# Three attentions of one kernel: head pairs, normalised weights and plain transposes

## What was changed

- In the dilated and the neighbourhood attention the weights are scaled by the inverse row sums in SBUF, in place, and then turned by plain transposes instead of matmuls against a diagonal matrix. The scaling is done by GpSimd ("G") for items that stand beside units, and by VectorE ("V") or shared between both in bare slots. GpSimd had no work before.
- The negated row maximum comes from the reduction itself, without a second small instruction.
- The neighbourhood attention keeps one bank of PSUM, not two, for its results, and the ring for all else has one more.
- The mla attention takes the same slots: pairs of heads, the score matmuls of the rotary part of two heads one behind the other in two halves of TensorE's rows, values with the result already turned (the second transpose is gone), scaling of the weights by VectorE, and the first slots between the units of the value projection.

```diff
-    def __init__(self, k, tag, items, begin, keys, bufs, groups, alone=(7,)):
+    def __init__(self, k, tag, items, begin, keys, bufs, groups, by):
         self.tag, self.items, self.begin, self.keys, self.groups = tag, items, begin, keys, groups
         self.weights, self.turned, self.k = bufs[0:4], bufs[4:8], k
-        self.slots, self.alone = max(begin) + 4, alone
+        self.slots, self.by = max(begin) + 4, by
 
     def due(self, slot, after):
...
         begin = [9 * hq + (2 * c + t) * (2 if hq < 3 else 1) for hq, c, t in items]
         return Attention(self, "dil", items, begin, [512] * 16, [self.m["tmp"][:, i * 512:(i + 1) * 512] for i in range(8)],
-                         [(hq * 2 + c, t, 2) for hq, c, t in items])
+                         [(hq * 2 + c, t, 2) for hq, c, t in items], ["GG" if hq < 3 else "VG" for hq, _, _ in items])
...
-                         [(c, t, 4) for c, t in items], (6, 7))
+                         [(c, t, 4) for c, t in items],
+                         ["GG" if c < 2 else "VG" if t < 2 else "VV" for c, t in items])
...
+    def mla_attention(self):
+
+        items = [(pair, t) for pair in range(MLA_HEADS // 2) for t in range(2)]
+        return Attention(self, "mla", items, list(range(8)), [512] * 8,
+                         [self.m["tmp"][:, i * 512:(i + 1) * 512] for i in range(8)],
+                         [(pair, t, 2) for pair, t in items], ["VV"] * 8)
 
...
-    def attend(self, tag, items, scores, parts, width, values):
...
     def attend_slot(self, att, slot, scores, values):
         tag = att.tag
         for i in att.due(slot, 0):
...
             n_p = att.keys[i] // P
             for j in range(2):
                 ps = self.bank("turned", tag, i, j)
-                self.q.wait_ge(*self.at("diagonal", tag, i, j))
+                self.q.wait_ge(*self.at("normal", tag, i, j))
                 for c in range(n_p):
-                    self.mm(ps[:, c * P:(c + 1) * P], att.weights[(2 * i + j) % 4][:, c * P:(c + 1) * P],
-                            att.diagonal(i, j), True, True,
-                            *([("full", ("turned", tag, i, j))] if c == n_p - 1 else ()))
+                    self.transpose(ps[:, c * P:(c + 1) * P], att.weights[(2 * i + j) % 4][:, c * P:(c + 1) * P],
+                                   *([("full", ("turned", tag, i, j))] if c == n_p - 1 else ()))
         for i in att.due(slot, 3):
             group, place, places = att.groups[i]
             if place == 0:
-                self.bank("attended", tag, group, alone=att.alone[group % len(att.alone)])
+                self.bank("attended", tag, group, alone=7)
             self.q.wait_ge(*self.at("free", ("turned", tag, i, 0)))
             self.q.wait_ge(*self.at("free", ("turned", tag, i, 1)))
             events = [("values", tag, i)] + ([("full", ("attended", tag, group))] if place == places - 1 else [])
             values(att.items[i], i, self.k.ps("attended", tag, group), place, events)
 
-    def turn_rows(self, tag, n_tiles, n_chunks, last_item):
...
-                self.ring.remove(6)
                 self.ring.remove(7)
...
-        self.value_rows(("mla",), a["mla_w_uv_2"][0], lambda c: (b["ckv_hi"], b["ckv_lo"]), 4)
-        self.q.wait_ge(*self.at("free", ("v", "mla", 512, 3)))
-        self.q.wait_ge(*self.at("kr_done"))
-        self.q.wait_ge(*self.at("qr", MLA_HEADS // 2 - 1))
-
-        def scores(item, ps, event):
-            t, h = item
-            r = (h % 2) * ROPE
-            self.mm(ps[:, 0:n], b["qn"][:, h, t * P:(t + 1) * P], b["kn"][:, h, :], True, False)
-            self.mm(ps[:, 0:n], b["qr"][r:r + ROPE, h // 2, t * P:(t + 1) * P], b["kr"][r:r + ROPE, :],
-                    False, True, event)
-
-        def values(item):
-            h = item[1]
-            return [b["v"][:, c, h * P:(h + 1) * P] for c in range(4)]
-
-        self.attend("mla", self.k.mla_items(), scores, lambda item: 4, P, values)
-        self.turn_rows("mla", 2, DC, ("mla", 15))
+        att = self.k.mla_attention()
+        def scores(item, banks, events):
+            pair, t = item
+            tok = slice(t * P, (t + 1) * P)
+            self.q.wait_ge(*self.at("free", ("uk", 2 * pair + 1)))
+            self.q.wait_ge(*self.at("kr_done"))
+            self.q.wait_ge(*self.at("qr", pair))
+            for j, h in enumerate((2 * pair, 2 * pair + 1)):
+                self.mm(banks[j][:, 0:n], b["qn"][:, h, tok], b["kn"][:, h, :], True, False)
+            for j in range(2):
+                r = slice(j * ROPE, (j + 1) * ROPE)
+                self.mm(banks[j][:, 0:n], b["qr"][r, pair, tok], b["kr"][r, :], False, True, events[j])
+
+        def values(item, i, out, place, events):
+            pair, t = item
+            self.q.wait_ge(*self.at("free", ("v", "mla", 512 * (pair // 2), 3)))
+            for j, h in enumerate((2 * pair, 2 * pair + 1)):
+                for c in range(4):
+                    self.mm(out[:, j * S + t * P:j * S + t * P + P], b["v"][:, c, h * P:(h + 1) * P],
+                            att.turned[(2 * i + j) % 4][:, c * P:(c + 1) * P], c == 0, c == 3,
+                            *(events if c == 3 and j == 1 else ()))
+
+        slots = iter(range(att.slots))
+
+        def attend():
+            self.attend_slot(att, next(slots), scores, values)
+
+        self.ring.remove(7)
+        attend()
+        self.value_rows(("mla",), a["mla_w_uv_2"][0], lambda c: (b["ckv_hi"], b["ckv_lo"]), 4, attend)
+        for slot in slots:
+            self.attend_slot(att, slot, scores, values)
+        self.ring.append(7)
         self.project(("mla_out",), a["mla_w_o_2"][0], D, self.inputs("mla_rows", 0, S), S)
...
+        factor = float((NOPE + ROPE) ** -0.5)
...
-                self.q.e.activation(b["qn"][:, 2 * j + part, :], self.k.ps(*key)[:, 0:S], ACT.Copy).then_inc(
-                    *self.mark("kept", ("free", key)))
+                self.q.e.activation(b["qn"][:, 2 * j + part, :], self.k.ps(*key)[:, 0:S], ACT.Copy,
+                                    scale=factor).then_inc(*self.mark("kept", ("free", key)))
...
+        def attended(pair):
+            out = self.k.ps("attended", "mla", pair)[:, :].rearrange("p (h t) -> p h t", h=2)
+            self.free(self.in_free)
+            self.q.e.activation(self.m["in_hi"][:, 2 * pair:2 * pair + 2, 0:S], out, ACT.Copy).then_inc(
+                *self.mark("in_hi", ("in_hi", "mla_rows", pair)))
...
-                self.q.e.tensor_reduce(att.soft(i, j, 0), ps[:, 0:n], AX_X, ALU.max).then_inc(
-                    *self.mark("peak", ("peak", tag, i, j)))
-                self.q.wait_ge(*self.at("peak", tag, i, j))
-                self.q.e.tensor_scalar(att.soft(i, j, 1), att.soft(i, j, 0), -scale, None, ALU.mult).then_inc(
+                self.q.e.tensor_reduce(att.soft(i, j, 1), ps[:, 0:n], AX_X, ALU.max, negate=True).then_inc(
                     *self.mark("neg_peak", ("neg_peak", tag, i, j)))
         for i in att.due(slot, 1):
             for j in range(2):
                 self.q.wait_ge(*self.at("exp", tag, i, j))
                 self.q.e.reciprocal(att.soft(i, j, 3), att.soft(i, j, 2)).then_inc(
                     *self.mark("inverse", ("inverse", tag, i, j)))
-                self.q.wait_ge(*self.at("inverse", tag, i, j))
-                if i > 1:
-                    self.q.wait_ge(*self.at("full", ("turned", tag, i - 2, j)))
-                self.q.e.tensor_scalar(att.diagonal(i, j), self.m["ident"][:, :], att.soft(i, j, 3), None,
-                                       ALU.mult).then_inc(*self.mark("diagonal", ("diagonal", tag, i, j)))
+                if att.by[i][j] == "V":
+                    p = att.weights[(2 * i + j) % 4][:, 0:att.keys[i]]
+                    self.q.wait_ge(*self.at("inverse", tag, i, j))
+                    self.q.e.tensor_scalar(p, p, att.soft(i, j, 3), None, ALU.mult).then_inc(
+                        *self.mark("normal", ("normal", tag, i, j)))
...
+class Pool:
+    def __init__(self, k, e):
+        self.k, self.q, self.mark, self.at = k, Line(e), k.marks.mark, k.marks.at
+    def normalise(self, att):
+        for i, n in enumerate(att.keys):
+            for j in range(2):
+                if att.by[i][j] != "G":
+                    continue
+                p = att.weights[(2 * i + j) % 4][:, 0:n]
+                self.q.wait_ge(*self.at("inverse", att.tag, i, j))
+                self.q.e.tensor_scalar(p, p, att.soft(i, j, 3), None, ALU.mult).then_inc(
+                    *self.mark("scaled_weights", ("normal", att.tag, i, j)))
+    def program(self):
+        self.normalise(self.k.dilated_attention())
+        self.normalise(self.k.na_attention())
+        self.normalise(self.k.mla_attention())
...
```

More of the change, by code:

```diff
@@ L107, in soft @@
         return self.k.m["soft"][:, what, at:at + 1]
-    def diagonal(self, i, j):
-        at = (2 * i + j) % 4
-        return self.k.m["exp"][:, at * P:(at + 1) * P]
 class Shared:
@@ L162, in groups @@
```

(124 more changed lines are left out.)

## What the kernel has to compute

```python
# dilated: per head, three groups of keys, one softmax over all of them in effect
scores = einsum('bdhnqe,bdhnke->bdhnqk', qs, kw) * (E ** -0.5) + bias[:, None]
lse = logsumexp(scores, axis=-1)
o = einsum('bdhnqk,bdhnke->bdhnqe', exp(scores - lse[..., None]), vw)
...
wts = softmax(stack(lses), axis=0)
o = sum(wts[..., None] * stack(outs), axis=0)
# neighbourhood, latent tokens (context tokens: the dense form, 256 keys)
p = softmax(concatenate([s_win, s_ctx], axis=-1), axis=-1)
o = einsum('bhqij,biqjhd->bqhd', p_win, v_win) + einsum('bhql,blhd->bqhd', p_ctx, v_ctx)
# mla, 256 queries against 512 keys
s = (einsum('bqhd,bkhd->bhqk', qn_b, k_nope) + einsum('bqhr,bkr->bhqk', qr_b, k_rope)) * scale
p = softmax(s, axis=-1)
o = einsum('bhqk,bkhd->bqhd', p, v)
```

## Where the time went without the edit

| | before |
|---|---|
| median of 3 runs | 3047.86 us |
| the profiled execution: own time / span | 3049.58 / 3047.7 us |
| TensorE matmul busy | 2888.9 us (95%) |
| VectorE busy | 1773.0 us (58%) |
| ScalarE busy | 1121.0 us (37%) |
| GpSimd busy | 0.2 us |
| mean granted TensorE clock | 0.975 |
| chain that ended last, by engine | PE 87%, DVE 7%, ACT 4%, issue 2% |

### Its profile

One profiled execution on the slowest core, in us unless ns is written; L12 is line 12 of the kernel. 1 busy time (PEld: TensorE's weight loads), 2 busy tenths in 40 slices (PEclk: granted clock), 3 DMA queues, 4 the chain that ended last, 5 costly groups with the idle time before them and its releaser, 6 DMA issues.

```text
span 3047.7 us, 44078 instructions
## 1 busy us (share of the span) xinstructions
PE 2888.9 (95%) x18932; PEld 2613.2 (86%) x18932; DVE 1773.0 (58%) x2512; ACT 1121.0 (37%) x1471; POOL 0.2 (0%) x4
## 2 busy tenths in 40 slices
PE   8997998998999899799999988999998999989898
PEld 8997998998999799788888867888887888865898
DVE  6657666765455577665456454654556555563554
ACT  4434444444444444332223343321223212253443
POOL 0000000000000000000000000000000000000000
PEclk9999999999999899899999999999999999998999
DMA  7663565666544266453443401344344344231452
GB/s 252 219 196 125 166 201 173 206 216 211 163 138 130 83 209 200 144 164 113 152 132 118 111 28 56 125 132 158 114 149 138 111 152 142 84 114 34 153 181 97
DMA packets 410168, 440.94 MB, mean 145 GB/s; under 512 B 20402, under 2 KB 371574, under 8 KB 409846
## 3 DMA queue, kind: packets, MB, share of 16 engines
q1 hardware_dynamic: 409830, 437.67, 44.9%
q10 hardware_dynamic: 144, 0.46, 0.0%
HBM read 433.11 MB, written 4.98 MB: 144 GB/s over the span
## 4 chain that ended last, share of the span: by engine, by line
PE 87%; DVE 7%; ACT 4%; issue 2%; DMA 0%; DVEq 0%; ACTq 0%; SPq 0%
PE bank L264 86%; ACT hi L864 1%; DVE lo L1419 1%; PE bank L275 1%; DVE in_lo L1525 1%; DVE x L1575 0%; ACT tmp L908 0%; ACT in_hi L898 0%; DVE tmp L1514 0%; DVE tmp L1553 0%; DVE tmp L1714 0%; DVE stat L1499 0%; DVE stat L1501 0%; ACT stat L886 0%; ACT stat L888 0%
## 5 line engine op out<-in xcount | busy, mean ns | idle before, releaser
L264 PE MATMUL bank<-in_hi,hi 128*128 128x256 f32 (+1 forms) x3688 | 1184.4, 321 | 70.5 <-DVE in_lo L1525 36.9
L264 PE MATMUL bank<-in_lo,hi 128*128 128x256 f32 (+1 forms) x3688 | 1175.0, 319 | 0.0
L264 PE MATMUL bank<-in_hi,lo 128*128 128x256 f32 (+1 forms) x3688 | 1174.8, 319 | 0.0
L1419 DVE TENSOR_TENSOR lo<-raw,hi 128x2048 fp32r<-128x2048 f32 (+5 forms) x360 | 768.2, 2139 | 492.5 <-ACT hi L864 492.1
L864 ACT ACTIVATE hi<-raw 128x2048 fp32r<-128x2048 f32 (+5 forms) x360 | 643.0, 1789 | 674.1 <-PE bank L264 674.0
L264 PEld LDWEIGHTS bank<-in_hi,hi 128*128 128x128 f32 x3688 | 713.1, 193 | 127.5 <-issue 37.6
L264 PEld LDWEIGHTS bank<-in_hi,lo 128*128 128x128 f32 x3688 | 713.4, 193 | 45.1
L264 PEld LDWEIGHTS bank<-in_lo,hi 128*128 128x128 f32 x3688 | 713.8, 194 | 44.1
L264 PE MATMUL bank<-h_hi,hi 128*128 128x256 f32 (+1 forms) x1548 | 493.0, 318 | 13.0 <-DVE h_lo L1790 6.3
L264 PE MATMUL bank<-h_hi,lo 128*128 128x256 f32 (+1 forms) x1548 | 490.0, 317 | 0.0
L264 PE MATMUL bank<-h_lo,hi 128*128 128x256 f32 (+1 forms) x1548 | 489.9, 316 | 0.0
(11 more groups left out here) (152 smaller groups left out, 1866.2 us busy)
## 6 DMA issues: line engine op xcount, KB each, us to landing
raw<-in_ffn_w_gate SPq DMA_DIRECT2D x88, 1024.0 KB, 5.4
raw<-in_ffn_w_up SPq DMA_DIRECT2D x88, 1024.0 KB, 5.4
raw<-in_ada_w SPq DMA_DIRECT2D x72, 1024.0 KB, 5.2
raw<-in_ffn_w_down SPq DMA_DIRECT2D x61, 1024.0 KB, 5.2
raw<-in_attn_w_qkv SPq DMA_DIRECT2D x36, 1024.0 KB, 5.0
raw<-in_ffn_w_down SPq DMA_DIRECT2D x20, 768.0 KB, 4.8
raw<-in_ab_w_in SPq DMA_DIRECT2D x8, 1024.0 KB, 5.6
raw<-in_ffn_w_down SPq DMA_DIRECT2D x12, 512.0 KB, 3.9
```

What stands on the lines that cost most here:

```text
L264: done = self.q.e.matmul(out, lhs, rhs, start=start, stop=stop)
L1419: self.q.e.tensor_tensor(lo[:, 0:n], raw[:, 0:n], hi[:, 0:n].bitcast(F32), ALU.subtract).then_inc(*self.mark("lo_split", ("lo", j)))
```

## Measured

New time over old: 0.9853, so faster.

| | before | after |
|---|---|---|
| median of 4 runs | 3047.61 us | 3002.80 us (3001.97 to 3004.40) |
| ratio, 95% interval | | 0.9853 (0.9838 to 0.9868) |
| the profiled execution: own time / span | 3049.58 / 3047.7 us | 3001.97 / 2999.9 us |
| TensorE matmul busy | 2888.9 us | 2842.3 us |
| VectorE / ScalarE / GpSimd busy | 1773.0 / 1121.0 / 0.2 us | 1751.8 / 1118.1 / 71.6 us |

The kernel became 44.8 us faster; 3006 us was predicted. The median before is now that of four runs. In the file after, line 261 is the helper of matmuls and 272 that of transposes.

What follows compares the result with a forecast made beforehand. TensorE was taken to bound the kernel where the change acts. 26 us from the turns and 15.5 from the mla attention made 41.5 us: 3047.9 - 41.5 = 3006 us, predicted between 2994 and 3022.

Steps and rivals of the forecast that it cites:

- That TensorE is the bound and its time comes off the end: Middle of the dilated attention: TensorE busy 49.58 of 50 us, so time it is spared comes off the end.
- The turns: Dilated and neighbourhood attention: transposes instead of matmuls against diagonals spare 224 x 0.143 = 32 us, of which 26 counted.
- The price of a tile: Turns against the diagonals: 34.0 + 25.7 us over 224 tiles, 0.266 us each, against 0.123 for a plain transpose.
- The allowance of 6 us for bare slots: Bare slots, where VectorE and ScalarE are nearly as long as TensorE: 6 us of the turns' gain left there.
- Two rotary matmuls in two halves of the rows: Mla attention: two heads' 64-row rotary parts run at once, sparing 1.04 us per pair, 8 us over 8 pairs.
- Half clock in the mla attention: First mla scores: granted clock 0.50 costs about 7 us in all; half counted as gained.
- The reason given: Mla attention: with the pause behind the value projection gone, the clock may hold.
- The wait of 2.75 us filled by the first scores: Behind the mla value projection: the first scores fill the 2.75 us wait, 2 us counted.
- The final turn of the rows: Mla attention: the final turn of the rows goes, sparing 1.97 us.
- The way to a slower kernel: Some 50 GpSimd scalings, slow or holding up VectorE, each delay TensorE over 1 us: about 3060 us; slower 0.04.

## Afterwards

### Why the prediction was right, and which of its terms were off

The main cause of the 44.8 us: TensorE bounds the three attentions, and it was spared work and waits in three places. Turning the weights by transposes instead of plain float32 matmuls is worth 18.4 us: with the matmuls put back alone the kernel took 3021.15 us and not 3002.80. The rebuilt mla attention is worth 19.8 us from the end of its key projection to its output projection, 54.3 us instead of 74.1; with the rotary matmuls of two heads no longer side by side the kernel took 3016.93 us, 14.1 more. One more bank of PSUM for the scores of the neighbourhood attention is worth 4.4 us: with the two separate result banks put back the kernel took 3007.22 us. The three make 42.6 us. The sum is rough, since the 19.8 is read from two executions that lie 47.8 us apart and not 44.8; what is left is not attributed by a run (the dilated attention became 13.3 us shorter, of which the turn explains 11.1), and the negated row maximum was not tried by itself.

The total was forecast well, 41.5 us, but partly by luck, because errors cancelled. Point by point:

- That TensorE is the bound and its time comes off the end: right where it was looked at. In a middle stretch of the dilated attention it is busy 49.58 of 50 us before and after.
- The turns, 32 us on paper and 26 in effect: too much. The price of a tile, 0.266 us, was taken as a group's busy time by its count, and such a sum also holds the end of each group's last matmul (1.95 us busy where the next instruction starts after 1.88) and a slow spell behind a wait (16 records in 3.55 us, with a granted clock of 0.50 from 1008 to 1010 us). From one instruction's start to the next, eight tiles take 1.88 us by matmuls and 0.97 by transposes, a gain of 0.114 us a tile and not 0.143, 25.5 us in all. The allowance of 6 us for bare slots (those without a projection unit beside them) was about right: 25.5 less the 18.4 to 19.4 measured leaves 6 to 7. Of these, 4 are seen as longer waits of TensorE for the exponentials and the scaling; the rest is open.
- Two rotary matmuls in two halves of the rows, 8 us: right in kind, a little small. With each head's rotary part put behind its own first part a slot of two heads took 6.83 us and not 5.59; 8 x 1.24 = 9.9 us. The Trainium skill (TensorE: Matmul & The Clock Gate, Part 3: Packing small matmuls — row/col tiling) says that matmuls on different row groups overlap; this trace agrees, eight score records taking 2.87 us side by side and 4.1 apart.
- Half clock in the mla attention, 7 us of which half was counted: too little. It cost about 8.4 us (a granted clock of 0.54 over 16 us, 0.98 over the next 49.6), and all of it is gone. The reason given, that the pause would be gone, is not enough: two pauses of 1.45 and 1.40 us came in its place without a fall, and with a pause of 2.75 us put back before the scores the clock stayed at 1.00 too. Nor does the order of the scores bring the fall alone. In the table "late" means that all slots of the attention stand behind the value projection, and "apart" that each head's rotary part follows its own first part:

| kernel | pause before scores | rotary matmuls | lowest clock in the scores |
|---|---|---|---|
| before | 2.75 us | apart | 0.50 |
| after, apart: second slot | 1.45 us | apart | 0.50 |
| after, apart: third slot | 1.40 us | apart | 1.00 |
| late slots, apart | none | apart | 1.00 |
| after | 1.45 us | side by side | 1.00 |
| late slots, pause put back | 2.75 us | side by side | 1.00 |
| late slots | none | side by side | 1.00 |

The clock fell only where there was a pause and the rotary matmuls stood apart, but once it held with both. Each of these kernels also has its pause at another moment, and no run holds that moment fixed. So why the half clock is gone stays open: that it was the new order of the scores is likely and not shown.

- The wait of 2.75 us filled by the first scores, 2 us counted: wrong. The slots between the value units brought two waits of their own, 1.45 and 1.40 us, for ScalarE, which has the splits of weights, the key and value copies and the exponentials to do in the same stretch. With all slots behind the value projection the kernel took 2999.09 us, 3.7 less. The pause itself came from a wait for the last value copies that the new scores no longer have: with the slots late and that wait put back, the pause was 2.75 us again and the kernel took 3003.11 us.
- The final turn of the rows, 1.97 us: right, with the wait before it some 2.2 us.
- The extra bank for the neighbourhood attention's scores: not in the sum at all. The prediction has no term for it, though the waits stood in the trace before (10.1 us for the exponentials, nine times, up to 1.6). They were in the main scores waiting for a bank: with the bank taken away again 8.9 us of such waits came back, seven of them. One in the timeline of the kernel before, beside a unit whose matmuls come behind the slot that it holds up:

```profile
1784.07 0.70 PE L264 MATMUL bank<-work 64*128 64x256 f32 x4 [1.24 <-ACT work L1128]
```

- The way to a slower kernel, a GpSimd so slow that each scaling holds TensorE up by over 1 us: it did not happen. A scaling of 128x512 takes 1.56 us at the median, over three times VectorE's 0.49, but beside units it has the time; TensorE waited 4.9 us for all 48 of them, 0.43 of it beside a unit. What the kernel would take with VectorE doing them all was not tried.

Against the sum, the turn gave 7 us less and the filled wait 2 less, the clock 5 more, the rotary part 2 more, and the bank that was not seen 4 more: together 2 of the 3.3 us that the change gave beyond the 41.5.

### What to carry to other kernels

Price an instruction on the engine that bounds by the distance from start to start in the timeline, not by busy time over count. Before adding work to fill a pause, ask what the pause waits for: here dropping the wait was worth 3.7 us more than filling it. Where the first matmul of a step waits for another engine, ask whether it waits for data or for a buffer, here a PSUM bank, that this engine has to free.

### What was not expected of the hardware

The fall of the granted clock to 0.50 did not follow from the length of the pause before it: it fell behind a pause of 1.45 us with 64-row float32 matmuls apart, held behind one of 1.40 us in the same trace, and held behind one of 2.75 us with these matmuls side by side. Why is left open.

One GpSimd scaling took twice its usual time beside VectorE, in the kernel after and in all six experiments (3.24 us each time). The tile's row after, and two instructions of each engine at one time, GpSimd's with two scalings in 4.78 us, the second of which takes 3.24:

```profile
L2052 POOL TENSOR_SCALAR work<-work,soft x20: 922/1562/3241, 1735.3 to 1798.5; 128x512 f32<-128x512 f32 x12, 128x256 f32<-128x256 f32 x8
```

```profile
1735.34 4.78 POOL L2052 TENSOR_SCALAR work<-work,soft 128x512 f32<-128x512 f32 x2 [728.97 <-DVE soft L1789]
```

```profile
1735.75 2.42 DVE L1382 TENSOR_TENSOR lo<-raw,hi 128x2048 fp32r<-128x2048 f32 x1 [0.45 <-ACT hi L842]
1738.09 1.70 DVE L1852 TENSOR_TENSOR work<-work,const 128x512 f32<-128x512 f32 x2
```

VectorE's subtraction of two SBUF tiles runs over the same time and takes 2.42 us where it usually takes 2.29, and the pair of mask additions behind it takes 1.70 us where a pair takes 1.29 elsewhere. The Trainium skill (GPSIMD Engine Reference, Specifications) says that GpSimd shares its SBUF interfaces with VectorE and contends with its instructions that have two SBUF inputs. At this place the trace agrees. At twelve others it does not show it: in the dilated attention the second scaling of a pair overlaps the start of the same subtraction by 0.6 to 0.8 us, and both take their usual time, as here:

```profile
806.08 3.11 POOL L2052 TENSOR_SCALAR tmp<-tmp,soft 128x512 f32<-128x512 f32 x2 [805.66 <-DVE soft L1789]
```

```profile
808.36 2.29 DVE L1382 TENSOR_TENSOR lo<-raw,hi 128x2048 fp32r<-128x2048 f32 x1 [1.71 <-ACT hi L842]
```

What makes the one scaling so slow is open; TensorE waited 0.43 us behind it.
